# First attention's query tiles projected ahead of the compression tiles

**Trace summary.** One profiled execution on the slowest core, in us unless ns is written; L12 is line 12 of the kernel. 1 busy time (PEld: TensorE's weight loads), 2 busy tenths in 40 slices (PEclk: granted clock), 3 DMA queues, 4 the chain that ended last, 5 costly groups with the idle time before them and its releaser, 6 DMA issues.

```text
span 2344.2 us, 36267 instructions
## 1 busy us (share of the span) xinstructions
PE 2155.8 (92%) x15673; PEld 1163.9 (50%) x15673; DVE 1133.3 (48%) x1692; ACT 825.8 (35%) x1338; POOL 261.2 (11%) x332
## 2 busy tenths in 40 slices
PE   6798889999999998799889999998987888999998
PEld 3646554444444442688634444454465435444444
DVE  4755764445333447544454445333535554555221
ACT  3333763322223347212243223333324434323122
POOL 2501331000001010222110000011001012100000
PEclk8898999999999997899989999998998999999999
DMA  4452002333222310200013332332320011332320
GB/s 129 118 137 73 2 1 72 108 108 91 98 96 93 92 34 5 87 4 3 3 54 100 99 108 80 127 123 62 112 72 19 1 54 57 105 105 94 108 90 36
DMA packets 203843, 173.61 MB, mean 74 GB/s; under 512 B 20416, under 2 KB 179332, under 8 KB 203684
## 3 DMA queue, kind: packets, MB, share of 16 engines
q1 hardware_dynamic: 203130, 171.22, 24.0%
q10 hardware_dynamic: 554, 0.07, 0.0%
HBM read 169.18 MB, written 2.10 MB: 73 GB/s over the span
## 4 chain that ended last, share of the span: by engine, by line
PE 80%; DVE 9%; ACT 6%; issue 3%; POOL 2%; SPq 0%; DMA 0%; POOLq 0%; DVEq 0%; ACTq 0%
PE banks L1068 48%; PE banks L1111 16%; PE banks L1314 5%; POOL arena L929 2%; PE banks L1149 2%; ACT w_hi L1554 1%; DVE w_lo L2024 1%; PE banks L1326 1%; ACT arena L1659 1%; PE banks L1169 1%; PE banks L1483 1%; DVE banks L2120 1%; PE banks L1126 1%; ACT arena L1669 1%; PE banks L1486 1%
## 5 line engine op out<-in xcount | busy, mean ns | idle before, releaser
L1068 PE MATMUL banks<-arena,w_hi 128*128 128x512 f16 (+1 forms) x2112 | 613.1, 373 | 6.2 <-DVE arena L2044 3.9
L2024 DVE TENSOR_TENSOR w_lo<-wring,w_hi 128x2048 bf16<-128x2048 f32 (+3 forms) x162 | 356.2, 2200 | 460.2 <-ACT w_hi L1554 456.6
L1554 ACT ACTIVATE w_hi<-wring 128x2048 f16<-128x2048 f32 (+3 forms) x162 | 294.6, 1821 | 460.5 <-PE banks L1111 266.0
L1068 PE MATMUL banks<-arena,w_lo 128*128 128x512 f16 (+1 forms) x1056 | 394.4, 373 | 0.0
L1111 PE MATMUL banks<-arena,w_hi 128*128 128x512 f16 x1216 | 362.8, 380 | 10.9 <-DVE xT L2099 4.4
L1068 PEld LDWEIGHTS banks<-arena,w_hi 128*128 128x128 f16 x2112 | 206.7, 98 | 245.9 <-DVE arena L2044 5.7
L1068 PE MATMUL banks<-h_hi,w_hi 128*128 128x512 f16 (+1 forms) x680 | 262.0, 385 | 17.3 <-DVE h_lo L2044 12.2
L1068 PE MATMUL banks<-h_lo,w_hi 128*128 128x512 bf16 (+1 forms) x680 | 261.5, 385 | 0.0
L1068 PE MATMUL banks<-h_hi,w_lo 128*128 128x512 f16 (+1 forms) x680 | 261.3, 384 | 0.0
L929 POOL TENSOR_TENSOR arena<-arena,ntmp 128x512 f32<-128x512 f32 (+1 forms) x80 | 102.9, 1287 | 1324.4 <-ACT ntmp L1584 1261.1
L1111 PE MATMUL banks<-arena,w_lo 128*128 128x512 f16 x608 | 230.9, 380 | 0.0
(11 more groups left out here) (382 smaller groups left out, 2627.6 us busy)
## 6 DMA issues: line engine op xcount, KB each, us to landing
wring<-in_w_ffn_in SPq DMA_DIRECT2D x88, 512.0 KB, 5.2
wring<-in_w_ff SPq DMA_DIRECT2D x32, 1024.0 KB, 5.1
wring<-in_w_ffn_out SPq DMA_DIRECT2D x20, 1024.0 KB, 5.0
wring<-in_rw_w_in SPq DMA_DIRECT2D x11, 1024.0 KB, 5.2
wring<-in_w_in SPq DMA_DIRECT2D x11, 1024.0 KB, 5.2
wring<-in_nsa_w_in SPq DMA_DIRECT2D x7, 1024.0 KB, 5.2
wring<-in_w_mem_kv SPq DMA_DIRECT2D x4, 1024.0 KB, 6.1
wring<-in_w_o SPq DMA_DIRECT2D x4, 1024.0 KB, 6.6
```

The costliest lines, as they stand in the source:

```text
L1068: last = mm(v, p[0], p[1], start=(i == 0), stop=(i == len(prods) - 1))
L1554: A(w_hi[:, at[0] % NSPLIT, 0:w["size"]], wring[:, w["slot"], 0:w["size"]], ACT.Copy).then_inc(split_hi, 1)
L2024: V.tensor_tensor(w_lo[:, sl, 0:w["size"]], wring[:, w["slot"], 0:w["size"]], w_hi[:, sl, 0:w["size"]], ALU.subtract).then_inc(split_lo, 1)
```

**Starting point.**

| | before |
|---|---|
| median of 3 runs | 2348.53 us (2347.48 to 2350.18) |
| profiled execution | 2346.11 us, its span 2344.2 us |
| mean granted TensorE clock | 0.958 |
| TensorE busy | 2155.8 us (92%) |
| VectorE busy | 1133.3 us (48%) |
| ScalarE busy | 825.8 us (35%) |

**Reference program.**

```python
hn = _rmsnorm(x, norm1[i]); mn = _rmsnorm(mem, norm_mem[i])
proj = h @ w_in                       # h is hn
q, kc, vc, ks, vs, kw, vw, gl, q_mem = _split(
    proj, [MIX_WIDTH] + [KV_WIDTH] * 6 + [3 * MIX_HEADS, MEM_WIDTH])   # 768, 256 x 6, 36, 256
...
kc_b = _compress(kc, cmp_pos[0], cmp_w1[0], cmp_w2[0])
vc_b = _compress(vc, cmp_pos[1], cmp_w1[1], cmp_w2[1])
...
def _compress(kv, pos, w1, w2):
    ...
    blocks = kv[:, idx] + pos[None, None, :, None, :]
    hid = jax.nn.gelu(jnp.einsum('bnlgd,lde->bnge', blocks, w1))
    return jnp.einsum('bnge,ed->bngd', hid, w2)
...
k, v = jnp.split(mem_n @ w_kv, 2, axis=-1)      # _mem_attention, mem_n is mn
```

**Change tried.** The six query tiles (`nsa_q`) are named first, so that their panels arrive first, and are made ahead of the compression tiles; the row sums follow the second query tile instead of the second compression tile. The gate tile and the other ten tiles (`nsa_rest`) stay where they were, behind the memory and the compression. VectorE waits for the root ahead of the query tiles, and the counters of the high and low parts of queries and keys go on from six in the second list.

```diff
--- before.py
+++ after.py
@@ -447,6 +447,17 @@
         wn = a["nsa_w_in"][0]
         nsa_jobs, cmp_jobs = [], []
 
+        slopes = alibi_slopes(H1)
+        pair = lambda h: (h // 6) * 3 + h % 3
+        for gp in range(2):
+
+            for r in range(3):
+                w = split_panel(KC, P, *[
+                    ((lambda s, gg=gg: s[:, 0:KC * P].rearrange("p (k g d) -> p k g d", k=KC, g=2)[:, :, gg, :]),
+                     wn[:, (3 * (2 * gp + gg) + r) * HD:(3 * (2 * gp + gg) + r + 1) * HD].rearrange("(k p) d -> p k d", p=P))
+                    for gg in range(2)])
+                t, mm, v = feature_tile(w, 0, P, hT, "v")
+                nsa_jobs.append((t, mm, [x[:, gp * 3 + r, :] for x in qT], v, qscale[:, gp * 3 + r:gp * 3 + r + 1]))
         cmp_src = [blk(20, 4), blk(48, 4)]
         for j in range(2):
             w = columns(wn, MIX + j * KV, KV)
@@ -482,17 +493,7 @@
             jobs.append((t, mm, vm[l][:, :, :], v, range(2)))
             mem_jobs.append(jobs)
         cmp_res = [tile("v") for _ in range(2)]
-        slopes = alibi_slopes(H1)
-        pair = lambda h: (h // 6) * 3 + h % 3
-        for gp in range(2):
-
-            for r in range(3):
-                w = split_panel(KC, P, *[
-                    ((lambda s, gg=gg: s[:, 0:KC * P].rearrange("p (k g d) -> p k g d", k=KC, g=2)[:, :, gg, :]),
-                     wn[:, (3 * (2 * gp + gg) + r) * HD:(3 * (2 * gp + gg) + r + 1) * HD].rearrange("(k p) d -> p k d", p=P))
-                    for gg in range(2)])
-                t, mm, v = feature_tile(w, 0, P, hT, "v")
-                nsa_jobs.append((t, mm, [x[:, gp * 3 + r, :] for x in qT], v, qscale[:, gp * 3 + r:gp * 3 + r + 1]))
+        nsa_q, nsa_rest = nsa_jobs, []
         w = columns(wn, MIX + 6 * KV, 36)
         gate_job = token_tile(w, 0, 36, hT, range(TT), "v")
         for c0, dst in ((MIX + 2 * KV, ksT), (MIX + 4 * KV, kwT), (MIX + 6 * KV + 36, qmT)):
@@ -500,12 +501,13 @@
             for c in range(2):
                 whole = dst is qmT
                 t, mm, v = feature_tile(w, c * P, P, hT, "v")
-                nsa_jobs.append((t, mm, dst[:, c, :] if whole else [x[:, c, :] for x in dst], v, HD ** -0.5 if whole else 1.0))
+                nsa_rest.append((t, mm, dst[:, c, :] if whole else [x[:, c, :] for x in dst], v, HD ** -0.5 if whole else 1.0))
         for c0, v_ in ((MIX + 3 * KV, vs), (MIX + 5 * KV, vw)):
             w = columns(wn, c0, KV)
             for i in range(2):
                 t, mm, v = token_tile(w, 0, KV, hT, range(2 * i, 2 * i + 2), "va"[i % 2])
-                nsa_jobs.append((t, mm, v_[:, 2 * i:2 * i + 2, :], v, range(2 * i, 2 * i + 2)))
+                nsa_rest.append((t, mm, v_[:, 2 * i:2 * i + 2, :], v, range(2 * i, 2 * i + 2)))
+        nsa_jobs = nsa_q + nsa_rest
 
         cmp_bank = lambda i, e: bank[4 + 2 * e + i // 2][:, i % 2 * 6 * NCMP:i % 2 * 6 * NCMP + 6 * NCMP]
         cmp_turns = [range(0, 4), range(4, 8), range(8, H1)]
@@ -1190,7 +1192,8 @@
                                       (vb[:, POS:POS + 2 * CS], rows[0:2 * CS, 2, :])])
                 turned(t, [(bank[t.bank][:, tt * P:tt * P + P], x_panels[tt // 2]["v"][:, tt % 2, k * P:k * P + P]) for tt in range(TT)])
             pe.wait_ge(consts, 1)
-            gemm(cmp_jobs, n1a, n1a, 1)
+            gemm(nsa_q, n1a, n1a, 1)
+            gemm(cmp_jobs)
             arrived(mem_panel)
             for k, t in enumerate(mem_tiles):
                 turned(t, [(bank[t.bank][:, (2 * kk + tt) * P:(2 * kk + tt) * P + P],
@@ -1242,8 +1245,9 @@
                         last = nc.tensor.transpose(bank[4 + x % 4][0:NCMP, i * P:i * P + P], CU[:, i * H1 + x, :], ident[:])
                     last.then_inc(cmp_t, 1)
 
-            gemm(nsa_jobs, then={5: lambda: gemm([gate_job]), 7: cmp_scores, 12: lambda: cmp_turned(cmp_turns[0]),
-                                 13: lambda: cmp_turned(cmp_turns[1]), 14: lambda: cmp_turned(cmp_turns[2])})
+            gemm([gate_job])
+            gemm(nsa_rest, then={1: cmp_scores, 6: lambda: cmp_turned(cmp_turns[0]),
+                                 7: lambda: cmp_turned(cmp_turns[1]), 8: lambda: cmp_turned(cmp_turns[2])})
             if upto == "nsa":
                 return
             read_out(pe, jobs_of(nsa_jobs))
@@ -1634,8 +1638,8 @@
                     last = A(dst[:, i, :], v[:, i, :], ACT.Identity, scale=rcol[:, c0 + tt:c0 + tt + 1])
                 last.then_inc(evac_a, 1)
 
-            def plain(jobs, then={}):
-                nlist = 0
+            def plain(jobs, then={}, n0=0):
+                nlist = n0
                 for i, (t, _, dst, v, sc) in enumerate(jobs):
                     split_to(splits_until(t.split + AHEAD, t.split))
                     if isinstance(dst, list):
@@ -1701,6 +1705,7 @@
             for k in range(KC):
                 square(n1a, k)
             root(n1a).then_inc(d_root, 1)
+            plain(nsa_q)
             for t, _, _, _, _ in cmp_jobs:
                 split_to(splits_until(t.split + AHEAD, t.split))
             for k, t in enumerate(mem_tiles):
@@ -1732,9 +1737,10 @@
                     A(PTc[0:NCMP, cmp_head(x), :], bank[4 + x % 4][0:NCMP, :], ACT.Copy).then_inc(cmp_pt, 1)
 
             m = gate_job[0].split
-            plain(nsa_jobs, {5: lambda: split_to(splits_until(m + AHEAD, m)), 6: gates_exp, 9: cmp_exp,
-                             12: lambda: cmp_copies(cmp_turns[0]), 13: lambda: cmp_copies(cmp_turns[1]),
-                             14: lambda: cmp_copies(cmp_turns[2])})
+            split_to(splits_until(m + AHEAD, m))
+            plain(nsa_rest, {0: gates_exp, 3: cmp_exp,
+                             6: lambda: cmp_copies(cmp_turns[0]), 7: lambda: cmp_copies(cmp_turns[1]),
+                             8: lambda: cmp_copies(cmp_turns[2])}, len(nsa_q))
             if upto == "nsa":
                 return
             m = wo_jobs[0][0][0].split
@@ -2051,12 +2057,12 @@
                     last = V.tensor_scalar(dst[:, i, :], v[:, i, :], rcol[:, c0 + tt:c0 + tt + 1], None, ALU.mult)
                 last.then_inc(evac_v, 1)
 
-            def plain(jobs, rows=rsb[:, :], c0=0, then={}):
+            def plain(jobs, rows=rsb[:, :], c0=0, then={}, n0=0):
                 back = None
                 for i, (t, _, dst, v, sc) in enumerate(jobs):
                     split_to(splits_until(t.split + AHEAD, t.split))
                     if isinstance(dst, list):
-                        n = 0 if back is None else back[0] + 1
+                        n = n0 if back is None else back[0] + 1
                         if n >= 2:
                             dve.wait_ge(qk_lo, n - 1)
                         tile_in(t)
@@ -2075,6 +2081,8 @@
                         back = None
                     if i in then:
                         then[i]()
+                if back is not None:
+                    qk_rest(*back)
 
             def qk_rest(n, dst, sc):
 
@@ -2196,10 +2204,11 @@
                                            ALU.add)
                 last.then_inc(cmp_pos, 1)
 
+            dve.wait_ge(d_root, n1a["r"] + 1)
+            plain(nsa_q)
             for n, (t, _, dst, v, c) in enumerate(cmp_jobs):
                 split_to(splits_until(t.split + AHEAD, t.split))
                 tile_in(t)
-                dve.wait_ge(d_root, n1a["r"] + 1)
                 for g in range(2):
                     gs = slice(g * HD, g * HD + HD)
                     V.scalar_tensor_tensor(dst[0:HD, 2 * c + g, :], v[gs, :], 1.0 / HS, rsb[gs, :], ALU.mult, ALU.mult)
@@ -2285,9 +2294,10 @@
                     dve.wait_ge(cmp_t, x + 1)
                     V.tensor_copy(PTc[0:NCMP, cmp_head(x), :], bank[4 + x % 4][0:NCMP, :]).then_inc(cmp_ptv, 1)
 
-            plain(nsa_jobs, then={5: gates_in, 7: cmp_peaks, 8: cmp_shifted, 10: cmp_weights,
-                                  12: lambda: cmp_copies(cmp_turns[0]), 13: lambda: cmp_copies(cmp_turns[1]),
-                                  14: lambda: cmp_copies(cmp_turns[2])})
+            gates_in()
+            plain(nsa_rest, then={1: cmp_peaks, 2: cmp_shifted, 4: cmp_weights,
+                                  6: lambda: cmp_copies(cmp_turns[0]), 7: lambda: cmp_copies(cmp_turns[1]),
+                                  8: lambda: cmp_copies(cmp_turns[2])}, n0=len(nsa_q))
             if upto == "nsa":
                 return
             m = wo_jobs[0][0][0].split
```

**Estimate beforehand.** Around the change TensorE was taken to wait for VectorE, which empties compression tiles only once the root is there. 5.2 us of waiting and 0.9 of cast, less 0.5 for pace, gave 5.6 us less: 2342.9 us, range 2338.5 to 2347.5.

**Outcome.** The edit hardly moved the run time (-0.26%).

| | before | changed |
|---|---|---|
| median of 9 runs | 2348.53 us (2347.48 to 2350.18) | 2341.85 us (2340.47 to 2344.68) |
| ratio, 95% interval | | 0.9974 [0.9964, 0.9984] |
| profiled execution, its span | 2346.11 us, 2344.2 us | 2341.85 us, 2340.1 us |

The account below looks back on a forecast made before the run.

Parts of the forecast that it names:

- TensorE waits for VectorE through the four banks: Last memory transposes: held by the four-bank rotation until the fourth compression tile is empty at 65.76 us.
- a query tile in that place costs VectorE little: Between row sums and compression: VectorE needs two short instructions for a query tile, TensorE about 5.2 us.
- this saving: End of compression: TensorE's lead of 8 us over the last emptying shrinks to the last tile's 2.8 us, 5.2 us less.
- 0.5 for the pace: Emptying of compression tiles: 0.5 us taken off the gain because VectorE is slower than TensorE.
- 8 us ahead of VectorE: Before the change: TensorE ends the two tiles after the row sums near 58 us, 8 us ahead of the last emptying.
- the chain of the memory behind the last emptying: Memory stage: its ScalarE and VectorE work behind the last emptying moves unchanged.
- the head: Ahead of the root: the half-width first weight panel halves its 1.90 us cast, 0.9 us less.
- The way to a slower kernel: Ahead of the squares: second and third query panels land 8 us late, shifting the root; about 2351 us, slower chance 0.08.

**Why the prediction was right, and which term was mis-sized.**

The main cause of the 6.7 us is VectorE's backlog of compression tiles. Before the change, the root (the factor of the norm, without which VectorE can empty none of these tiles) came at 47.24 us, four compression tiles at 5.25 us each followed on VectorE, and TensorE, which had made the last of them at 58.38 us, could not finish the memory transposes before 65.76 us, when the last was empty. With VectorE's adds of the positions left out, so that such a tile costs 2.8 us, the old order took 2340.87 us and the new one 2339.60 us: 1.3 us apart instead of 6.7. Attention then started 1.8 us apart instead of 8.2, and 1.7 us of that is a root that came earlier.

- The prediction said that TensorE waits for VectorE through the four banks, at the last memory transposes. The trace shows it: that wait was 5.7 us before and 1.7 us after.
- It said that a query tile in that place costs VectorE little and that VectorE then empties compression tiles at nearly TensorE's pace, with only the last one's 2.8 us left over. Measured: the first is taken up at 71.31 us, as soon as it is made, the four take 18.5 us, and the last is empty 3.2 us after TensorE has made it (86.65 and 89.82 us). It sized this saving as 5.2 us, less 0.5 for the pace. The trace gives 5.2 us for it: 31.1 us of query tiles (six of 5.18 us) went ahead of it, while the end of the compression, relative to the root, came 25.9 us later (18.5 us behind the root before, 44.4 after). That these agree is in part luck. The prediction let TensorE be 8 us ahead of VectorE before the change; its own numbers (45 us, 10.4 and 3) give 58.4 us for TensorE's end and 7.4 us ahead, and that was measured (58.38 and 65.76 us). From 7.4 to 3.2 us are 4.2 us. The other 1.0 us is TensorE's clock, whose cost the sum took to be the same in both orders: the matmuls fell from 0.63 to 0.38 us each 5.8 us behind the row sums before the change and 3.7 us behind them after it (granted clock 0.50 and 0.79 from 45 to 50 us). In the old order without the adds this came 2.4 us behind the row sums, so this difference is not shown to come from the change.
- It said that the chain of the memory behind the last emptying moves unchanged: it moved by 24.06 us at its head and 24.03 us at its end.
- The mis-sized term is the head, all that stands ahead of the root. The prediction gave 0.9 us to the narrower first panel's cast on ScalarE. That cast was 0.85 us shorter (1.05 instead of 1.90), but the first square came only 0.50 us earlier (28.25 instead of 28.75), as the cast began 0.25 us later (20.51 instead of 20.26) and two narrow casts ahead of the square took 1.99 us where one wide one had taken 1.90. Yet the root came 1.84 us earlier. Of the 1.34 us that this leaves, 1.09 lie on GpSimd: its first add for the row sums took 2.13 instead of 3.22 us, because less of VectorE's subtraction for the weights' low parts ran into it. With those subtractions doubled in the changed kernel the add took 4.41 us and the kernel 2345.12 us.
- The way to a slower kernel that it named, query panels that land late and hold up the squares, did not come about: ScalarE cast the second and third panel from 26.35 us on without a wait. With only two query tiles moved ahead, and so a wide compression panel in third place, ScalarE did wait for that panel, 0.38 us.
- Predicted were 5.6 us less; attention started 8.2 us earlier (204.21 instead of 212.43 us), and the medians differ by 6.7 us. Up to attention the sum is short by 0.9 us in the head, by the 0.5 us taken off for pace, and by 1.2 us of small differences behind the compression (0.72 us of them an idle stretch of TensorE in the old order, at 159.37 us), which no run ties to the change. Whether some of the 8.2 us is given back behind attention stays open; the timed runs of one kernel spread over 3 to 6 us.

That four query tiles lie between the row sums and the compression matters too: with only two moved ahead, and none in between, attention started 3.3 us earlier instead of 8.2. Of the 4.9 us between the two, 2.25 are a root that came later in that kernel (47.65 instead of 45.40 us) and 2.4 are backlog: VectorE came to the first compression tile only at 55.28 us and emptied the last 4.5 us after TensorE had made it (69.26 and 73.78 us).

**What to carry to other kernels.**

Where a factor that comes late (here the root of a deferred norm) gates all emptying, put first on the matrix engine the tiles that are cheap to empty, and tiles that are dear to empty where the other engine can keep pace with their making. Count the backlog from the moment that emptying may begin: the cost of emptying the tiles that are made by then, and for each further tile the cost of emptying less the cost of making. The work moved is not the gain; the gain is the wait that it fills.

**What the hardware showed.**

A GpSimd add of 128x512 float32 stood still while VectorE made a subtraction with both inputs in SBUF. Alone it took 1.28 us; with 0.99, 1.19, 2.08 and 3.27 us of subtraction still to run when it began, in four kernels, it took 2.13, 2.33, 3.22 and 4.41 us, and each time it ended 1.14 us after the last subtraction. In the last case three subtractions in a row were in its way, and it got no turn in between. The Trainium skill, page "SBUF — State Buffer", section "Who interferes with whom", says that a VectorE instruction with two SBUF inputs contends with a GpSimd instruction that reads SBUF, and calls the pair of ports that the two share an exclusive lock; the trace agrees, with the numbers just given.
